# Conversions of expert weights moved from the attention part and the gates stage to the stages behind them

## The edit

The plan of attention gets 66 conversions, one each 6.6 us, in place of 72 at 6.0. The gates stage gets 12, one in two steps, in place of 24. Seven are issued by GpSimd in the routing stage after each of its seven scaled tiles, and the remaining eleven after the last of those. SyncE's waits for conversions follow: the first expert weights wait for the conversions of attention alone, and each later load waits for those 66, or for all 96 from expert 22 on.

```diff
@@ -374,14 +374,15 @@
 
 
 LATE_LOAD = 5
+CONV_GATES = 12
 ACT_COUNT = 0.0
 ACT_N = ()
 EARLY = (-298, -297.5, -180, -170)
 SCORE_LEAD, SEARCH_LEAD = 70.0, 60.0
 GEN_RANK = -190
 POOL_RANK = 130
-CV_FROM, CV_EVERY = 80.0, 6.0
-CONV_FRONT = 72
+CV_FROM, CV_EVERY = 80.0, 6.6
+CONV_FRONT = 66
 ITEMS = [(p,) + it for p in range(NT) for it in score_items(p)]
 SC_LAST = {p: max(n for n, it in enumerate(ITEMS) if it[0] == p) for p in range(NT)}
 EARLY_ITEMS = sum(len(score_items(p)) for p in range(len(EARLY)))
@@ -1428,9 +1429,9 @@
         def branch_loaded(w):
             w.wait_ge(d_wb, 32)
 
-        def converted(w):
+        def converted(w, n):
             for i in range(CONV_DEEP):
-                w.wait_ge(d_conv[i], 16 * len(range(i, N_CONV, CONV_DEEP)))
+                w.wait_ge(d_conv[i], 16 * len(range(i, n, CONV_DEEP)))
 
 
         d_rc, d_wr, d_wo = sem("d_route_const"), sem("d_w_router"), sem("d_w_out")
@@ -1455,13 +1456,12 @@
             pool.dma_start(out=w_r[:, :, 0:4], in_=wgr_d.rearrange("(p k) n -> p k n", k=KC)).then_inc(d_wr, 16)
             pool.dma_start(out=w_r[:, :, 4:36], in_=wer_d.rearrange("(p k) n -> p k n", k=KC)).then_inc(d_wr, 16)
             pool.dma_start(out=w_out, in_=wout_d.rearrange("(m p) n -> p m n", p=128)).then_inc(d_wo, 16)
-            step = -(-(N_CONV - CONV_FRONT) // 24)
             i = CONV_FRONT
             for t in range(24):
                 w.wait_ge(s_gate, 4 * t + 2)
                 if t in (8, 16):
                     load_gates(pool, t // 8 + 1)
-                for _ in range(min(step, N_CONV - i)):
+                while i < CONV_FRONT + CONV_GATES * (t + 1) // 24:
                     convert(pool, w, i)
                     i += 1
 
@@ -1569,7 +1569,7 @@
                     w.wait_ge(s_add, 2 * t + 1)
                     load_h(sp, t + 6)
                 if t in (6, 9):
-                    converted(w)
+                    converted(w, CONV_FRONT)
                     load_gu_w(sp, t // 3 - 2)
                     load_d_w(sp, t // 3 - 2)
             w.wait_ge(s_join, 2 * NT)
@@ -1595,6 +1595,10 @@
                     w.wait_ge(d_ur[t % 6], 16 * (t // 6))
                     w.wait_ge(s_flip2, t - 5)
                 pool.tensor_tensor(out=xn2[t % 6], in0=t32, in1=gbc[1], op=ALU.mult).then_inc(s_xpool, 1)
+                if CONV_FRONT + CONV_GATES + t // 2 < N_CONV:
+                    convert(pool, w, CONV_FRONT + CONV_GATES + t // 2)
+            for i in range(CONV_FRONT + CONV_GATES + NT // 2 - 1, N_CONV):
+                convert(pool, w, i)
 
         def act_route(act, w):
             gates_ended(w)
@@ -1930,6 +1934,7 @@
             for x_ in range(x0, x1):
                 if x_ + 4 < N_EXP:
                     w.wait_ge(s_gu, 2 * x_ + 2)
+                    converted(w, CONV_FRONT if 3 * (x_ + 5) <= CONV_FRONT else N_CONV)
                     load_gu_w(sp, x_ + 4)
                 if x_ > 0 and x_ + 3 < N_EXP:
                     w.wait_ge(s_prj, 4 * x_)
```

## What the kernel has to compute

```python
u = _rmsnorm(h, norm1_g[l])
q, c, iq, ik, iw, pv, gates = jnp.split(u @ w_in[l], split_at, axis=-1)
...
attn = _sparse_attention(q_abs, iq, iw, c, ik, w_uv[l], k_top)      # top-256 keys by indexer score
pool = _multiscale_pool(pv, w_pool[l], pool_scale[l])
g_attn, g_pool = jnp.split(jax.nn.sigmoid(gates), 2, axis=-1)
merged = g_attn * (attn @ w_branch_attn[l]) + g_pool * (pool @ w_branch_pool[l])
h = h + merged @ w_out[l]
h = h + _hier_moe(_rmsnorm(h, norm2_g[l]), ...)                     # top-1 group, top-2 expert in it
# per expert: hg = silu(u @ w_gate) * (u @ w_up); y += (hg * gate) @ w_down
# w_gate, w_up: 32 x (1024 x 256) float32; w_down: 32 x (256 x 1024) float32
```

## The kernel as it stood

| what | before |
|---|---|
| median time | 1184.27 us |
| the profiled execution, its own time | 1179.0 us |
| its span, slowest core | 1177.4 us (cores 1157.4 to 1177.4) |
| PE / DVE / ACT / POOL busy | 878.1 / 716.0 / 622.5 / 440.0 us |
| queue q0 (GpSimd's DMAs) | 87.38 MB, 44.9% of 16 engines |
| queue q1 (SyncE's and ScalarE's) | 86.57 MB, 22.7% |
| issue of conversions, first and last | 91.7 us, 690.6 us |
| median from issue to landing of a conversion | 6.7 to 7.9 us |

### One profiled run, no edit

The page is one execution under the profiler, slowest core; times in us unless marked ns, Lnnn a source line. Parts: engine busy times, 40 slices in busy tenths (PEclk is TensorE's granted clock), DMA queues, the critical chain, the costliest instruction groups (busy, mean ns, idle before and its releaser), DMA issues.

```text
span 1177.4 us, 23205 instructions; the slowest of 8 cores (1157.4 to 1177.4 us)
## 1 busy us (share of the span) xinstructions
PE 878.1 (75%) x7679; PEld 478.2 (41%) x7679; DVE 716.0 (61%) x1231; ACT 622.5 (53%) x929; POOL 440.0 (37%) x809
## 2 busy tenths in 40 slices
PE   2789866678776788899899999896387888877000
PEld 1454322224333334456344444453275666654000
DVE  3677799999999988634243443457523333333795
ACT  3778699878887865666222222464043433332343
POOL 1325777545555687510111100121143443432122
PEclk9999999979999978999899999998588988998555
DMA  7625565665556699891699990563089999995993
GB/s 163 153 73 78 84 97 90 91 89 90 91 90 97 101 118 115 111 146 21 117 125 116 115 169 7 180 251 117 22 279 319 324 310 331 338 334 184 305 390 157
DMA packets 67723, 188.08 MB, mean 160 GB/s; under 512 B 11384, under 2 KB 23928, under 8 KB 61456
## 3 DMA queue, kind: packets, MB, share of 16 engines
q0 software_dynamic: 44720, 87.38, 44.9%
q1 hardware_dynamic: 18272, 86.57, 22.7%
q10 hardware_dynamic: 4608, 12.58, 2.7%
HBM read 223.51 MB, written 88.08 MB: 265 GB/s over the span
## 4 chain that ended last, share of the span: by engine, by line
PE 40%; issue 16%; DVE 16%; DMA 13%; POOL 8%; ACT 6%; POOLq 0%; DVEq 0%; ACTq 0%; another core or an unknown queue 0%; SPq 0%
DVE R L1177 9%; DMA R<-u_rows,R 7%; PE pd L1487 5%; PE ps L1487 5%; PE pd L1971 4%; DMA R<-y_rows 3%; PE ps L1988 3%; PE pd L1476 2%; PE pd L1481 2%; PE pd L1850 2%; ACT R L1024 2%; PE pd L1388 2%; POOL R L864 2%; POOL R L871 2%; DMA R<-w_in 2%
## 5 line engine op out<-in xcount | busy, mean ns | idle before, releaser
L1177 DVE TENSOR_SCALAR_CACHE_REDUCE R<-R 128x1296 bf16<-128x1296 f32 (+13 forms) x225 | 312.3, 1426 | 31.6 <-POOL R L871 29.8
L1057 ACT ACTIVATE R<-pd 128x1024 bf16<-128x1024 f32 x152 | 153.4, 1021 | 55.7 <-PE pd L1393 50.7
L1024 ACT ACTIVATE R<-pd 128x800 bf16<-128x800 f32 (+14 forms) x176 | 140.3, 839 | 13.4 <-PE pd L1350 12.4
L2085 DVE COPY R<-ps 128x512 f32<-128x512 f32 x64 | 44.2, 690 | 124.8 <-PE ps L1988 110.0
L864 POOL TENSOR_SCALAR R<-R 128x1 f32<-128x1 f32 x225 | 73.9, 329 | 117.2 <-DVE R L1177 112.3
L1350 PE MATMUL pd<-R 128*128 128x400 bf16 (+14 forms) x352 | 92.1, 365 | 31.4 <-ACT R L1024 28.1
L1971 PE MATMUL pd<-R 128*128 128x192 bf16 x1024 | 102.6, 257 | 8.0 <-issue 8.0
L1506 DVE TENSOR_TENSOR R<-R,pd 128x512 f32<-128x512 f32 x64 | 43.9, 688 | 103.8 <-ACT R L1496 71.6
L1971 PEld LDWEIGHTS pd<-R 128*128 128x128 bf16 x1024 | 90.1, 103 | 30.1 <-issue 22.9
L871 POOL TENSOR_SCALAR R<-R 128x1 f32<-128x1 f32 x225 | 86.4, 384 | 36.9 <-POOL R L864 33.9
L1388 PE MATMUL pd<-R 128*128 128x512 bf16 x304 | 94.6, 394 | 2.1 <-ACT R L1024 1.9
(11 more groups left out here) (261 smaller groups left out, 1590.8 us busy)
## 6 DMA issues: line engine op xcount, KB each, us to landing
R<-expert_bf SPq DMA_DIRECT2D x32, 1024.0 KB
R<-x SPq DMA_DIRECT2D x32, 512.0 KB, 5.5
expert_bf<-w_eg POOLq DMA_DIRECT2D x32, 512.0 KB, 6.9
expert_bf<-w_eu POOLq DMA_DIRECT2D x32, 512.0 KB, 6.7
expert_bf<-w_ed POOLq DMA_DIRECT2D x32, 512.0 KB, 7.9
R<-expert_bf SPq DMA_DIRECT2D x32, 512.0 KB
R<-y_rows SPq DMA_DIRECT2D x16, 1024.0 KB, 28.2
out<-R ACTq DMA_DIRECT2D x16, 512.0 KB, 9.9
```

The costliest lines, as they stand in the source:

```text
L1024: act.activation(out=relu_buf(n)[:, :, 0:c1 - c0], in_=src[:, :, 0:c1 - c0], func=AF.Relu).then_inc(relu.sem, 1)
L1057: act.activation(out=pT[g % 3], in_=v3(doubles[BANKS_OF[('lg', g)][0] // 2][:, 0:1024], 128), func=AF.Exp, scale=ATTN_SCALE).then_inc(expe ...
L1177: dve.tensor_scalar(out=junk2[JUNK[p]][:, 0:S], in0=score3[BUF[p]][:, PAD:PAD + S], scalar1=mids[:, n - 1:n], scalar2=None, op0=ALU.is_ge, ...
```

## Expected

It took TensorE and full DMA engines to bound gates, nearly TensorE the projection, DMA beside TensorE the experts, an interplay of engines attention. Late conversions +18, absorbed -2, attention -4 gave +12 us: 1196 us, range 1181 to 1211 us.

## Measured

The kernel now needs 2.9% more time.

The changed kernel took 1220.05 us (median of 4 runs, 1216.36 to 1224.37) beside 1183.89 us for the kernel before: a ratio of 1.0287, 95% interval 1.0245 to 1.0330, so 34 us slower (the two medians lie 36 us apart). The prediction was 1196 us with a range of 1181 to 1211 us: the direction held, the size was nearly three times too small.

What follows compares the result with a forecast made beforehand.

Steps and rivals of the forecast that it cites:

- The conversions in gates held up nothing, so taking them out gives nothing: Gates stage: TensorE, busy 90.00 of 90 us, never paused for the twelve conversions there, so removing them gives nothing.
- A conversion takes 4.4 us of full DMA time, eighteen take 79 us: After gates: price taken between at most 3.6 us (attention part) and 5.2 us (gates), for eighteen added conversions.
- Some 61 us of DMA time are free beside and behind the projection, so fourteen of the eighteen fit: Free DMA time of 30 us beside and 31 us behind the projection; some 18 us of conversions run past it.
- 2 us of the delay are absorbed, and attention gets 4 us shorter: 2 us of delay absorbed; in attention, six fewer issues of 0.60 to 0.77 us on GpSimd, counted as 4 us.
- The fetch waits because it is issued behind the conversions: Before the experts: GpSimd issues the first row fetch behind eleven conversions, so it lands late, against 5.5 us before.

## Afterwards

### Why the prediction missed the size

The main cause of the 34 us is this. Eight of the eleven conversions issued behind the last projection were still under way when GpSimd issued the first fetch of expert rows. TensorE waited for that fetch 41.8 us in place of 6.5, and the experts' stage, with the DMA engines at a share of 0.96 after and 0.97 before, gave nothing back. With the eleven put back into the gates stage the wait was 6.5 us and the kernel 1.0028 (1.0001 to 1.0056) of the one before.

**The conversions in gates held up nothing, so taking them out gives nothing: right.** TensorE was busy 90.00 of 90 us before and after, while the DMA share fell from 1.03 to 0.49. As many as 23 or 24 there held up nothing. With thirty the kernel was 24 us slower, with a 16.8 us stop of TensorE for weights behind the conversions.

**A conversion takes 4.4 us of full DMA time, eighteen take 79 us: too low.** From the first of the eighteen issues, at 753.6 us, to 846 us the DMA share rose from 0.40 to 0.99 of 92.4 us, by 54.5 us, while ten conversions landed and an eleventh was about half done: some 5.2 us each, an estimate from these rows. The last seven, nearly alone, landed 4.7 us apart. In all that is about 54.5 + 36 = 90 us to the landing of the last at 882 us. Whether the 5.2 us are the conversions' own or those of the other transfers, which took longer beside them, the share doesn't say. The prediction had the nearer row: one conversion each 5.2 us had filled the engines in the gates stage, and it took a value between that and 3.6 us, an upper bound from the attention part. With 5.2 us the sum would have put 94 - 61 = 33 us past the first fetch, and not 18. The Trainium skill, HBM Reference, section Specifications (TRN2), gives about 358 GB/s per core when both cores of a pair stream. By that figure a conversion, 1 MiB read and 0.5 MiB written, would take 4.4 us, an estimate; the trace has 4.7 us nearly alone, which is 335 GB/s, and more beside other work. The profile's own rate between 846 and 884 us was 122 GB/s at a share of 1.00; the 0.5 MiB written in 4.7 us are 112 GB/s, so that rate fits the written bytes alone, and a low one is no sign of room.

**Some 61 us of DMA time are free beside and behind the projection, so fourteen of the eighteen fit: this is the step that failed.** The sum, 79 us of work in 61 us of room, put 18 us, four conversions, past the first fetch. Eight were left, some 36 us. Ten had landed by then, not fourteen. Two of its terms were mis-sized:

- The work was about 90 us and not 79, as said above.
- The room was 55 us and not 61. GpSimd issues the first conversion after its first scaled tile, at 753.6 us, and the DMA share from 740 us to there was 0.55, as before the change: 6 us of the room were over before there was anything to fill them. From then on the share was 0.98 and 1.00, so the pace of the issues lost hardly more.

With both, 90 - 55 = 35 us run past the border, and the wait grew by 35 us. The first fetch of the kernel before, which the prediction put at 5.5 us, took at most 3.7 us; the 5.5 us were those of the second. That changes nothing in the sum.

**2 us of the delay are absorbed, and attention gets 4 us shorter: neither came.** The experts' stage gave back nothing measurable: from the end of the wait to the end of the kernel the eight cores took 321 to 329 us before and 323 to 339 us after. TensorE started the gates stage at 549 to 567 us on the eight cores before and at 561 to 571 us after. The kernel that has the changed attention part and none behind the projection was 3.3 us slower, not 4 faster. Six issues of 0.6 to 0.77 us of GpSimd were counted as time on the path, with nothing to show that they were on it. The traces point at attention for the 3.3 us: the mean start of the gates stage over the eight cores is 558.8 us in the one execution profiled before the change, and 561.3 to 565.4 us in the seven profiled executions that have the new plan. With one execution before, that doesn't settle it.

**The fetch waits because it is issued behind the conversions: right about the wait, incomplete about why.** The last write of `u_rows`, in ScalarE's queue, took 29 us in the changed kernel, and 31.5 us in the one with five behind the projection, where on the slowest core it made up some 5 us of the delay of the fetch. The Trainium skill, DMA: Bandwidth & Descriptors, section Queues, rings and completion order, says that each DMA engine goes round the queues that have work for it, packet by packet. The write in the changed kernel agrees: issued at 817.04 us it landed at 846.0, ahead of a conversion issued at 810.89 us that landed at 849.2. So it didn't stand behind all the conversions, but it wasn't quick beside them either. Nor is it only the first fetch that suffers. With the eleven issued behind the fetches of the first eleven experts, the first two fetches landed after less than 4 us each, later transfers took 26 to 39 us, and the kernel was 47 us slower.

### What to carry to other kernels

Where a stage is full on both TensorE and DMA and a later one is full on DMA alone or nearly so, count background transfers by what is left of them at the border. Here those left cost about 4 us of the kernel each, with eight in front of the first fetch and with eleven behind it; with fewer left, six or seven and two, it was 2 to 3 us each. Count the room before the border only from the first transfer's issue on, and price a transfer by the stage where the engines were full beside other work: with 5.2 us the sum comes to 33 us past the border, near the 35 us that were measured, and with 4.4 us to half of that. And a full queue that costs nothing is near its edge: twenty-four conversions beside TensorE's stage were free, thirty cost 24 us.

### What the runs showed beyond what was expected

- A DMA share of 1.00 is not one rate. Conversions landed 6.9 us apart beside other transfers and 4.7 us apart when nearly alone, both at a share of 1.00.
- The last 256 KB write of `u_rows`, from another queue, took 29 and 31.5 us beside conversions at the full share; in the kernel before, such writes took 2.8 us at the median.
- The gates stage took 23 or 24 conversions with no wait of TensorE, and with 30 it had one of 16.8 us, for one load of weights in the same queue that landed at 707.0 us and not at 691.1, as before.
